# Inverse softmax sums spread by transposes of a broadcast tile

### What does this kernel compute?

```python
# 8 heads of sparse causal attention, 4 heads of memory attention, head size 64
logits = einsum('bqhd,bqkhd->bhqk', qb, kg) * HEAD_DIM ** -0.5
p = softmax(where(valid, logits, -inf))
y_attn = einsum('bhqk,bqkhd->bqhd', p, vg)
...
p = softmax(einsum('bshd,bmhd->bhsm', mq, mk) * HEAD_DIM ** -0.5)
y_mem = einsum('bhsm,bmhd->bshd', p, mv)
x = x + concatenate([y_attn, y_pool, y_mem], -1) @ w_out
```

### Which lines change?

VectorE writes the inverse sums, each repeated 64 times along the row, into a new tile `rwide` in SBUF. TensorE transposes `rwide` in blocks of 128 columns, two heads to a block, where before it multiplied a broadcast column with the identity for each head. VectorE waits for its own reciprocal and, from the second group on, for the transposes of the group before to be done with `rwide`.

```diff
+    rwide = place("rwide", T, h_at + 8 * tile_b)
...
-                    for at_n in range(group_start(g), group_end(g)):
-                        j, h = divmod(at_n - group_start(g), 2)
-                        last = mm(bank[7][h * HD:(h + 1) * HD, j * P:(j + 1) * P],
-                                  rinv[:, at_n:at_n + 1].broadcast_to([P, HD]), con(C_ID, P))
+                    for j in range((group_end(g) - group_start(g)) // 2):
+                        last = nc.tensor.transpose(bank[7][:, j * P:(j + 1) * P], chunk(rwide, j, P),
+                                                   con(C_ID, P))
...
-                    V.reciprocal(rinv[:, units], rowsum[:, units]).then_inc(rinv_ready, 1)
+                    V.reciprocal(rinv[:, units], rowsum[:, units]).then_inc(rinv_done, 1)
+                    dve.wait_ge(rinv_done, l * 2 * TT + (g + 1))
+                    if g >= 1:
+                        dve.wait_ge(rt_done, l * 2 * TT + g)
+                    n = group_end(g) - group_start(g)
+                    V.tensor_copy(rwide[:, 0:n * HD].rearrange("p (u d) -> p u d", d=HD),
+                                  rinv[:, units].unsqueeze(2).broadcast_to([P, n, HD]))\
+                        .then_inc(rinv_ready, 1)
```

More of the change, by code:

```diff
@@ L334, in build @@
     p_ready = sem("p_ready")
+    rinv_done = sem("rinv_done")
     rinv_ready = sem("rinv_ready")
```

### What does the profiler show before the change?

The page is one execution under the profiler, slowest core; times in us unless marked ns, Lnnn a source line. Parts: engine busy times, 40 slices in busy tenths (PEclk is TensorE's granted clock), DMA queues, the critical chain, the costliest instruction groups (busy, mean ns, idle before and its releaser), DMA issues. The chain is left out here.

```text
span 1862.3 us, 33686 instructions
## 1 busy us (share of the span) xinstructions
PE 1849.0 (99%) x11709; PEld 1629.4 (87%) x11709; DVE 1183.3 (64%) x1925; ACT 994.1 (53%) x1610; POOL 671.1 (36%) x530
## 2 busy tenths in 40 slices
PE   9999999999999999999999999999999999999999
PEld 7999988887778899998889999888877788999887
DVE  6999821368753999951088998114787459899311
ACT  6444554565666544454474445546657564444642
POOL 2366611112511166631115666111226012666210
PEclk9999999999999999999999999999999999999999
DMA  8433398878337633378874334988781485333885
GB/s 229 122 106 98 115 216 192 187 186 193 78 92 179 149 113 97 106 184 200 187 175 111 95 111 129 209 193 198 179 211 33 100 205 130 105 99 112 203 187 141
DMA packets 78085, 277.21 MB, mean 149 GB/s; under 512 B 8624, under 2 KB 10928, under 8 KB 77744
## 3 DMA queue, kind: packets, MB, share of 16 engines
q1 hardware_dynamic: 48960, 175.67, 30.0%
q0 software_dynamic: 28464, 98.05, 29.6%
q10 hardware_dynamic: 576, 2.36, 0.4%
HBM read 175.91 MB, written 2.10 MB: 96 GB/s over the span
## 5 line engine op out<-in xcount | busy, mean ns | idle before, releaser
L557 POOL DMA_DIRECT2D w_lo<-raw x179 | 153.9, 870 | 774.4 <-ACT w_lo L1257 735.3
L629 POOL TENSOR_TENSOR w_lo<-s_sum,w_hi 128x512 fp32r<-128x512 f32 x200 | 321.9, 1623 | 239.7 <-ACT w_hi L1305 239.7
L1256 ACT ACTIVATE w_hi<-raw 128x1024 fp32r<-128x1024 f32 x155 | 164.0, 1058 | 337.4 <-PE bank L685 321.8
L685 PE MATMUL bank<-t_hi,w_hi 128*128 128x256 f32 x1152 | 326.3, 283 | 3.6 <-DVE zf L1785 3.6
L685 PE MATMUL bank<-t_lo,w_hi 128*128 128x256 f32 x1152 | 326.0, 283 | 0.0
L685 PE MATMUL bank<-t_hi,w_lo 128*128 128x256 f32 x1152 | 326.0, 283 | 0.0
L685 PE MATMUL bank<-a_hi,w_hi 128*128 (+1 forms) x832 | 324.6, 390 | 0.0
L685 PE MATMUL bank<-a_lo,w_hi 128*128 (+1 forms) x832 | 323.8, 389 | 0.0
L1305 ACT ACTIVATE w_hi<-s_sum 128x512 fp32r<-128x512 f32 x216 | 127.7, 621 | 274.5 <-DVE s_sum L1767 268.5
L685 PE MATMUL bank<-a_lo,w_lo 128*128 (+1 forms) x704 | 273.9, 389 | 0.0
L1697 DVE TENSOR_TENSOR a_hi<-zf,a_lo (+1 forms) x88 | 63.5, 726 | 322.2 <-ACT a_lo L1365 322.2
(11 more groups left out here) (212 smaller groups left out, 3886.5 us busy)
## 6 DMA issues: line engine op xcount, KB each, us to landing
raw<-weights SPq DMA_DIRECT2D x326, 512.0 KB, 4.2
w_lo<-raw POOLq DMA_DIRECT2D x179, 512.0 KB, 6.2
x<-x_t SPq DMA_DIRECT2D x4, 512.0 KB, 7.1
t_lo<-t_sum POOLq DMA_DIRECT2D x4, 512.0 KB, 5.9
b_lo<-hn POOLq DMA_DIRECT2D x4, 512.0 KB, 7.3
mem<-mem_t ACTq DMA_DIRECT2D x2, 1024.0 KB, 8.1
out_t<-x SPq DMA_DIRECT2D x8, 256.0 KB, 2.1
const<-consts SPq DMA_DIRECT2D x1, 481.5 KB, 9.2
```

The lines of the kernel that those rows point to most:

```text
L557: G.dma_start(w_lo[:, s], raw[:, s], accum_op=ALU.add).then_inc(w_ready[pos], 16)
L629: G.tensor_tensor(out=fast_weight(l, e, product, 0, True), in0=s_sum[i - 1][:, :], in1=fast_weight(l, e, product, 0, False).bitcast(f32), ...
L685: return nc.tensor.matmul(out_, lhsT, rhs, start=start, stop=stop, skip_group_check=True)
L1256: nc.scalar.activation(w_hi[:, s], raw[:, s], ACT.Copy).then_inc(w_hi_done, 1)
```

### How long did it take before?

| | before |
|---|---|
| median of 3 runs | 1865.03 us (1864.84 to 1866.87) |
| profiled execution, its own time | 1864.26 us |
| its span in the trace | 1862.3 us |
| TensorE matmul busy | 1849.0 us (99%) |
| VectorE busy | 1183.3 us (64%) |
| ScalarE busy | 994.1 us (53%) |
| granted TensorE clock, mean | 0.998 |

### Did it help?

The kernel needs nearly the same time, 0.26% more.

The changed kernel takes 1870.21 us (median of 9 runs, 1867.08 to 1872.19) against 1865.03 us before (9 runs, 1863.33 to 1866.87). The ratio is 1.0026, with a 95% interval of 1.0018 to 1.0034: slower, by about 5 us. The profiled execution took 1869.85 us, with a span of 1868.0 us against 1862.3.

The account below looks back on a forecast made before the run. TensorE was taken to set the pace almost everywhere in the mix stage. Of at most 5.0 us saved, roughly 1.0 us a layer, 2 in all, plus a little for smaller waits, would remain: 1862.5 us, range 1859.8 to 1865.5.

Parts of the forecast that it names:

- The saving on TensorE: Mix stage, transposes replacing spreading matmuls: 0.42 us back per head group, 0.21 per memory group, 5.0 us at most.
- What the saving is worth: Per layer, about three of four query tiles keep about 0.1 us, the last 0.63: roughly 1.0 us, 2 in all.
- The length of the write: VectorE's added write, with the wait on the reciprocal: 0.4 to 0.7 us per head group, 0.25 to 0.45 per memory group.
- the price of the chain in the first two tiles: VectorE's chain to the copy of transposed probabilities grows by about 0.35 us, so a tile's 0.63 us saving shrinks to 0.1.
- what the third and the last tile keep: Savings left on TensorE: about 0.1 us in a tile with a wait, 0.63 in the last, which has projection work between.
- the idle time of VectorE that was to take up the write of the head groups: Behind a head group VectorE has 1.41 us idle, which takes up the added write; behind a memory group it has not.
- The way to the other side: VectorE's chain absorbs little, every tile keeps nothing and loses 0.2 us in each of its groups; kernel ends near 1868 us.

### Why was the prediction wrong?

**The main cause.** The change makes the kernel 5 us slower because VectorE's new write stands ahead of a maximum and a copy that TensorE waits for, in a stretch where GpSimd's pooling holds VectorE up. Both conditions are needed, and taking either away removes nearly all of the loss. As changed, the attention stages of the two layers (from a layer's first transposes of probabilities to its last products with the memory values) together grew by 6.32 us. With the pooling on GpSimd left out of both kernels they grew by 0.77 us (0.27 and 0.50). With the write moved one unit later, behind that unit's maximum and copy, they grew by 0.50 us, and the kernel took 1864.71 us against about 1865 before. (The gain of the transposes, 1.59 us over both stages when they stood alone, lies within each of these sums. So even without GpSimd's work the write costs about 2.4 us, an estimate from 0.77 and 1.59, which is more than the transposes give.)

**The saving on TensorE was right in size.** The prediction put it at 0.42 us for a group of eight heads. From the eight transposes through the first products behind the spreading it took 2.92 us before (499.74 to 502.66) and 2.48 us in the changed kernel (498.39 to 500.87), 0.44 us less.

**What the saving is worth was too high.** The prediction let three query tiles of four keep 0.1 us and the last one 0.63, with the write's cost already taken off: 1.0 us a layer. With the new transposes and no write at all, the stages became only 0.80 and 0.79 us shorter. In the first two tiles the saving went into the wait for VectorE's copy, which grew from 0.41 to 1.07 us and from 0.39 to 0.79 us. VectorE's chain, the row of maxima, copies and the subtraction of a tile, set the pace there, though TensorE was busy for 99% of the time. In the first tile GpSimd had a part in it: the subtraction took 1.32 us, where it had taken 0.88 before. The third tile kept nothing (10.90 us against 10.91) and the last one its 0.62.

**The length of the write was right, undisturbed.** The prediction gave 0.4 to 0.7 us for 512 columns and 0.25 to 0.45 us for 256, with the wait on the reciprocal, and let VectorE's chain, from the first maximum around a memory group's sums to the copy that TensorE waits for, grow by 0.35 us. With the pooling on GpSimd left out of both kernels, the next maximum of the first tile starts 0.57 us after the reciprocal's start instead of 0.11 (0.46 us more), and 0.44 us instead of 0.09 behind a memory group (0.35 us more). The chain grows by 0.36 us, from 4.61 to 4.97, and the first two tiles become 0.15 us shorter in each layer, where the prediction had 0.2.

**The step that failed is the price of the chain in the first two tiles.** The prediction took the write's length from a copy of 0.73 us and did not look at GpSimd's row. The profile before had the warning: the same copy of 1,024 columns took up to 1.16 us beside GpSimd, and at most 0.69 us with the pooling left out. The copy and the GpSimd instruction beside it, in the kernel before:

```profile
516.70 1.16 DVE L2103 CAST w_hi<-raw 128x1024 fp32r<-128x1024 f32 x1
```

```profile
516.04 1.28 POOL L590 TENSOR_TENSOR u<-wb,u 64x512 f32<-64x512 f32 x1
```

In the first tile of the changed kernel the way from the first maximum to the awaited copy grew by 1.83 us instead of 0.35: the write stood for 1.33 us while a GpSimd instruction ran, and the subtraction further down took 1.32 us instead of 0.88. TensorE's wait went from 0.41 to 1.44 us. The first two tiles, which were to become 0.2 us shorter in each layer, became 3.35 and 1.92 us longer. With the write alone, and TensorE's old matmuls, the stages were 3.52 and 3.45 us longer and the kernel took 1872.64 us, so the transposes have no part in the loss. Nor does the stretched subtraction make it by itself. With the transposes alone it took 1.32 and 1.28 us, and with the write one unit later 1.42 us in the first layer, and those stages were 0.80 us shorter and 0.19 us longer.

The Trainium skill ("SBUF — State Buffer", section "Who interferes with whom") says that VectorE and GpSimd share a pair of SBUF ports, which one instruction holds to its end, that a copy within SBUF can need them, that a two-input operation on SBUF contends with GpSimd's reads, and that a sum along a row never contends. The runs agree in the durations: the copy took 1.33 us against 0.30 without GpSimd's work, the two-input subtraction 1.32 against 0.69, and the write done as a sum took at most 0.69 us in all 16 places.

**A second term was too high: what the third and the last tile keep.** They were to keep 0.1 and 0.63 us. GpSimd is idle there, and still the third tile (from the second pooling map to the last tile's first transposes) lost 0.66 us in one layer and 0.87 in the other: 11.57 and 11.78 us against 10.91. The last one gained 0.23 and 0.25. These waits of TensorE in the third tile of the changed kernel were not there before:

```profile
532.51 0.41 PE L1142 MATMUL bank<-const,prob 128*128 128x128 f32 x2 [0.26 <-DVE pt L480]
...
534.48 0.44 PE L687 MATMUL bank<-a_hi 64*128 64x128 f32 x4 [0.54 <-DVE negmax L2092]
...
539.44 0.30 PE L1142 MATMUL bank<-const,t 128*128 128x128 f32 x1 [0.52 <-DVE pt L480]
```

The first stands right ahead of the spreading. It is there with the write alone as well, and not with the transposes alone: the idle time of VectorE that was to take up the write of the head groups did not do so. The wait for the maximum is there with the transposes alone, and not with the write alone. Over the third and last tile together the write alone added 1.04 and 1.27 us (from 22.35 and 22.37 to 23.39 and 23.64), against the 0.63 and 0.65 us that the transposes alone gave back. By the prediction's own sum the stages were to become 1.9 us shorter, and they became 6.3 us longer; 5.7 us of these 8.2 lie in the first two tiles of the layers and 2.5 in the other two.

**The clock added to it in the profiled run.** Behind the wait of 1.44 us in the first layer the granted clock was 0.69 over 5 us, and three groups of work took 3.65 us instead of 2.11. The second layer had no such fall and was still 2.54 us longer, so this is an addition and not the cause. Executions whose mean granted clock was 1.000 say the same: the changed kernel took 1867.08 and 1867.87 us in them, and the kernel before 1862.26, 1862.31 and 1862.84 us in later series.

**The way to the other side was named, with a part of the reason.** The prediction's worst case, 1868 us, came from a VectorE chain that absorbs little. The time was 2 us above it, and what the prediction did not have is that GpSimd stretches the chain.

**What stays open.** The runs don't divide the loss in the first two tiles among the stretched instructions: write, cast and subtraction shift each other against GpSimd's. With the write done as a sum, which was not stretched itself, the first two tiles still grew by 0.69 us in one layer and 1.93 us in the other. How much of the saving GpSimd swallows with the transposes alone is open too, as they were not run without the pooling.

### What carries over to other kernels?

An engine that is busy for 99% of the span can still be paced by another one: look for the small waits that recur once in each tile, since a saving ends there. Before adding an instruction to a second engine, find what stands behind it in that engine's program and who waits for that, and put it behind the awaited work if its reader can wait. Take its price from rows in the very stretch where it will stand, with the row of the engine that may hold it up beside it.

### What did the runs show of the hardware?

- A VectorE copy from a source that repeats each element 64 times took 0.43 us for 512 columns and 0.29 us for 256; the same write as a sum took 0.69 and 0.42 us. From 256 to 512 columns it grew by 0.14 us, which would make 0.71 us for 1,024 columns, an estimate; a plain copy of 1,024 columns took 0.68 us without GpSimd's work. So the repeated source did not slow the copy.
- The same instruction waited for GpSimd or not by where it fell: 0.29 to 1.33 us for 256 columns in the changed kernel, 0.41 to 1.48 us for 512 with the write one unit later.
- The two-input subtraction of 512 columns took 0.69 us in each of its places without GpSimd's work, and up to 1.54 us beside it.
- A VectorE instruction that waits for the reciprocal ahead of it started 0.23 us after the reciprocal's start (496.45 to 496.68); one that does not wait started 0.12 us after it in the kernel before.
- A wait of TensorE of 1.44 us behind one of 0.20 us was followed by a fall of the granted clock, to 0.69 over 5 us, in one layer and not in the other. Ahead of both stood a wait of 0.57 us in the layer with the fall, and one of 0.20 us in the other.
